# Transposing the prompt's attention probabilities by DMA instead of by TensorE

## The edit

Pn gets a second buffer. The sync engine issues one transposing DMA for each row tile, from Pn to PT, with a semaphore for each parity of the tile. TensorE's transposes and ScalarE's copies go. The first group of products moves from step 4 to step 5 on TensorE, and its gating on VectorE with it. The bias loads on the sync queue come behind the transposes.

```diff
--- before.py
+++ after.py
@@ -280,9 +280,11 @@
         biasS = sb("bias_s", [128, 6, 128], F32)
         area(K0 + 32768)
         Pf = [sb(f"Pf{i}", [128, 1024], F32) for i in range(2)]
-        Pn = sb("Pn", [128, 1024], BF16)
+        Pn = [sb("Pn0", [128, 1024], BF16)]
         PT = [sb(f"PT{i}", [128, 8, 512], BF16) for i in range(2)]
         assert place["at"] <= L2
+        area(L3)
+        Pn.append(sb("Pn1", [128, 1024], BF16))
 
         area(W0)
         vnb = [sb(f"vnb{i}", [128, 768], BF16) for i in range(2)]
@@ -718,14 +720,6 @@
                     ins.then_inc(S["xp_sc"], up("xp_sc", t, half))
                     held[b] = ("Pf", t, 2 * half + 1)
 
-            def xp_tr(t):
-                pe.wait_ge(S["Pn"], at("Pn", t))
-                free(f"T{t % 2}")
-                for i in range(8):
-                    ins = pe.transpose(out=T[t % 2][:, i * 128:(i + 1) * 128], in_=Pn[:, i * 128:(i + 1) * 128], identity=ident[:])
-                ins.then_inc(S["pp_tr"], up("pp_tr", t))
-                held[f"T{t % 2}"] = ("PT", t)
-
             def xp_out(g, h):
                 b = take(("xo", g, h))
                 for c in range(2):
@@ -737,15 +731,14 @@
                 f = share(FILL_X, 9, n)
                 if n < 8:
                     xp_scores(n)
-                fill(f[0:1])
-                if n >= 1:
-                    xp_tr(n - 1)
-                fill(f[1:])
-                if n == 4:
-                    pe.wait_ge(S["PT"], at("PT", 3))
+                fill(f)
+                if n == 5:
+                    for t in range(4):
+                        pe.wait_ge(S[f"PT{t % 2}"], at(f"PT{t % 2}", t))
                     for h in range(4):
                         xp_out(0, h)
-            pe.wait_ge(S["PT"], at("PT", 7))
+            for t in range(4, 8):
+                pe.wait_ge(S[f"PT{t % 2}"], at(f"PT{t % 2}", t))
             for h in range(4):
                 xp_out(1, h)
 
@@ -1032,11 +1025,6 @@
                     act.activation(out=Pf[t % 2][:, h * 256:(h + 1) * 256], in_=P[bank_of["xp", t, h // 2]][:, (h % 2) * 256:(h % 2 + 1) * 256],
                                    func=AF.Exp, scale=scale, bias=anb[:, t, h:h + 1], accum_out=asm[:, t, h:h + 1]).then_inc(S["Pf"], up("Pf", t, h))
 
-            def xp_rows(t):
-                act.wait_ge(S["pp_tr"], at("pp_tr", t))
-                act.copy(out=PT[t // 4][:, :, (t % 4) * 128:(t % 4 + 1) * 128], in_=T[t % 2][:].rearrange("p (i t) -> p i t", i=8)
-                         ).then_inc(S["PT"], up("PT", t))
-
             for n in range(9):
                 f = share(FILL_X, 9, n)
                 if n < 8:
@@ -1045,8 +1033,6 @@
                         act.wait_ge(S["xs_pv"], at("xs_pv", 15))
                     xp_exp(n)
                 silus(f)
-                if n >= 1:
-                    xp_rows(n - 1)
 
 
             for t in range(9):
@@ -1639,9 +1625,9 @@
             load_out(1)
             for t in range(8):
                 pool.wait_ge(S["ars"], at("ars", t))
-                if t:
-                    pool.wait_ge(S["pp_tr"], at("pp_tr", t - 1))
-                pool.tensor_tensor(out=Pn[:].rearrange("p (h n) -> p h n", h=4), in0=Pf[t % 2][:].rearrange("p (h n) -> p h n", h=4),
+                if t >= 2:
+                    pool.wait_ge(S[f"PT{t % 2}"], at(f"PT{t % 2}", t - 2))
+                pool.tensor_tensor(out=Pn[t % 2][:].rearrange("p (h n) -> p h n", h=4), in0=Pf[t % 2][:].rearrange("p (h n) -> p h n", h=4),
                                    in1=ars[:, t, :].unsqueeze(2).broadcast_to([128, 4, 256]), op=ALU.mult).then_inc(S["Pn"], up("Pn", t))
             pool.wait_ge(S["xp_pv"], at("xp_pv", 1, 3))
             load_out(2)
@@ -1724,6 +1710,12 @@
 
             sp.wait_ge(S["spo"], last("spo"))
             sp.dma_start(out=wv_b[:], in_=dr["a_vnorm_w"].partition_broadcast(128)).then_inc(S["wv"], up("wv", by=16))
+            for t in range(8):
+                sp.wait_ge(S["Pn"], at("Pn", t))
+                sp.dma_start_transpose(out=PT[t // 4][:, :, (t % 4) * 128:(t % 4 + 1) * 128], in_=Pn[t % 2][:]
+                                       ).then_inc(S[f"PT{t % 2}"], up(f"PT{t % 2}", t, by=16))
+            for t in (6, 7):
+                sp.wait_ge(S[f"PT{t % 2}"], at(f"PT{t % 2}", t))
             sp.wait_ge(S["xp_sc"], at("xp_sc", 7, 1))
             sp.dma_start(out=biasT[:], in_=dr["biasT"]).then_inc(S["bias"], up("bias", "t", by=16))
             sp.dma_start(out=biasS[:], in_=dr["biasS"]).then_inc(S["bias"], up("bias", "s", by=16))
```

## The program it belongs to

```python
def memory_attention(q, mk, mv):
    s = jnp.einsum('bthd,bnhd->bhtn', q, mk).astype(jnp.float32) * (HD_X ** -0.5)
    p = jax.nn.softmax(s, axis=-1)
    return jnp.einsum('bhtn,bnhd->bthd', p.astype(mv.dtype), mv)
...
    branches = jnp.concatenate([a_o * jax.nn.silu(a_g),
                                o_b * jax.nn.silu(b_g),
                                o_x * jax.nn.silu(x_g)], axis=-1)
    y = x + branches @ w_out
```

## The kernel as it stood

| | before |
|---|---|
| median of 3 runs | 685.2 us (683.76 to 689.03) |
| span of the profiled execution, slowest core | 690.7 us (cores 678.8 to 690.7) |
| mean granted TensorE clock, die 0, die 1 | 0.981, 0.980 |
| TensorE busy | 640.5 us (93%) |
| VectorE, ScalarE, GpSimd busy | 274.7, 219.6, 176.5 us (40, 32, 26%) |
| DMA queue of GpSimd | 44.17 MB, 46.0% of the 16 engines' span |
| DMA queue of the sync engine | 53.04 MB, 22.7% |
| chain that ended last | TensorE 74%, DMA 9%, ScalarE 4% |

### Its profile

One profiled execution on the slowest core, in us unless ns is written; L12 is line 12 of the kernel. 1 busy time (PEld: TensorE's weight loads), 2 busy tenths in 40 slices (PEclk: granted clock), 3 DMA queues, 4 the chain that ended last, 5 costly groups with the idle time before them and its releaser, 6 DMA issues.

```text
span 690.7 us, 12984 instructions; the slowest of 8 cores (678.8 to 690.7 us)
## 1 busy us (share of the span) xinstructions
PE 640.5 (93%) x4821; PEld 379.2 (55%) x4821; DVE 274.7 (40%) x510; ACT 219.6 (32%) x477; POOL 176.5 (26%) x261
## 2 busy tenths in 40 slices
PE   4788798999999999999899898999999999999995
PEld 2345655566666568555456565666655544444442
DVE  0466668744100202433134534246325563343334
ACT  3456566532114112211125434353412211111122
POOL 4634245430002223221044434162321100000001
PEclk8998889999999999999999999999999999999998
DMA  8993340599800898999955499399999423354333
GB/s 201 314 240 124 122 152 33 68 183 176 153 4 0 138 158 124 208 195 218 193 114 107 84 142 157 75 129 141 185 221 177 80 85 121 134 201 153 122 123 121
DMA packets 62093, 98.04 MB, mean 142 GB/s; under 512 B 2640, under 2 KB 47440, under 8 KB 57296
## 3 DMA queue, kind: packets, MB, share of 16 engines
q0 software_dynamic: 48528, 44.17, 46.0%
q1 hardware_dynamic: 13504, 53.04, 22.7%
HBM read 125.49 MB, written 15.89 MB: 205 GB/s over the span
## 4 chain that ended last, share of the span: by engine, by line
PE 74%; DMA 9%; ACT 4%; issue 4%; DVE 4%; POOL 3%; SPq 1%; DVEq 0%; ACTq 0%; POOLq 0%
PE P L343 31%; PE P L780 18%; PE P L349 15%; DMA ss<-S0f 4%; DMA S0f<-s 3%; DMA xf<-xpre 2%; PE P L478 2%; PE T L367 1%; PE P L399 1%; POOL x_tok L1450 1%; ACT xsb L808 1%; POOL xsb L1450 1%; PE P L763 1%; PE P L526 1%; DVE preT L1088 1%
## 5 line engine op out<-in xcount | busy, mean ns | idle before, releaser
L343 PE MATMUL P<-hT,W 128*128 128x384 bf16 x1392 | 238.1, 328 | 4.2 <-ACT branchT L871 3.9
L343 PEld LDWEIGHTS P<-hT,W 128*128 128x128 bf16 x1392 | 133.8, 98 | 93.2 <-issue 11.0
L780 PE MATMUL P<-wo,branchT 128*128 128x512 bf16 x576 | 124.7, 379 | 0.0
L349 PE MATMUL P<-W,hT 128*128 128x384 bf16 x576 | 95.2, 326 | 0.0
L780 PEld LDWEIGHTS P<-wo,branchT 128*128 128x128 bf16 x576 | 56.2, 98 | 67.7
L349 PEld LDWEIGHTS P<-W,hT 128*128 128x128 bf16 x576 | 55.7, 98 | 37.1 <-issue 0.2
L871 ACT ACTIVATE branchT<-P 128x384 bf16<-128x384 f32 x48 | 23.4, 490 | 103.4 <-PE P L343 97.5
L1397 DVE TENSOR_TENSOR ysl<-P,xres 128x512 f32<-128x512 f32 x36 | 24.9, 692 | 74.7 <-PE P L780 74.3
L1065 ACT ACTIVATE xres<-ysl 128x2048 f32<-128x2048 f32 x8 | 15.3, 1910 | 94.9 <-DVE ysl L1397 94.9
L1434 POOL DMA_DIRECT2D W<-w_in x14 | 16.5, 1182 | 64.5 <-PE P L343 51.5
L1439 POOL TENSOR_SCALAR nms<-nss 128x1 f32<-128x1 f32 x19 | 4.5, 238 | 102.5 <-ACT mxsb L808 43.7
(11 more groups left out here) (192 smaller groups left out, 802.3 us busy)
## 6 DMA issues: line engine op xcount, KB each, us to landing
W<-w_in POOLq DMA_DIRECT2D x13, 1536.0 KB, 21.6
xf<-xpre SPq DMA_DIRECT2D x8, 1024.0 KB, 19.1
xf<-xp SPq DMA_DIRECT2D x8, 1024.0 KB, 5.3
wo<-w_out POOLq DMA_DIRECT2D x4, 2048.0 KB, 43.7
xres<-xp SPq DMA_DIRECT2D x8, 1024.0 KB, 4.8
yp<-ysl SPq DMA_DIRECT2D x8, 1024.0 KB, 4.0
S0f<-s SPq DMA_DIRECT2D x16, 288.0 KB, 9.0
ss<-S0f SPq DMA_DIRECT2D x16, 288.0 KB, 8.4
```

The lines of the kernel that those rows point to most:

```text
L343: ins = pe.matmul(P[b][0:m, 0:n], lhsT=w[:, k, c0:c0 + m], rhs=act_T[:, k, t0:t0 + n], start=(k == 0), stop=(k == 15))
L349: ins = pe.matmul(P[b][:, 0:n], lhsT=act_T[:, k, t0:t0 + 128], rhs=w[:, k, c0:c0 + n], start=(k == 0), stop=(k == 15))
L780: ins = pe.matmul(P[b][:, 0:512], lhsT=branchT[:, k, t * 128:(t + 1) * 128], rhs=wo[q][:, k, :], start=(k == 0), stop=(k == 15))
```

## Timing with the edit

New time over old: 1.0216, so slower.

| | before | after |
|---|---|---|
| median of four runs | 685.2 us (683.76 to 689.03) | 702.65 us (701.99 to 703.03, and one of 761.58) |
| ratio, 95% interval | | 1.0216 (1.015 to 1.0281) |
| span of the profiled execution | 690.7 us (cores 678.8 to 690.7) | 701.0 us (cores 688.6 to 701.0) |
| mean granted clock, die 0, die 1 | 0.981, 0.980 | 0.974, 0.971 |
| TensorE busy | 640.5 us | 639.8 us |

A forecast was written before the change was run, and what follows sets the result against it. TensorE was taken as the bound: 3.6 us gained from the transposes, about 3 us given back waiting for a last transfer of 7 us, hence 685.5 us, as good as unchanged, with a range of 680 to 712 us.

The forecast's parts named there:

- likeliest case: Whole kernel: 685.5 us, as good as unchanged; a time within 1% of the kernel before was given 0.56.
- TensorE is the bound, and the eight rows of transposes are worth 3.6 us: Around the change TensorE is nine tenths or more busy; 64 transposes leave it, 0.45 us per row, 3.6 us gained.
- ScalarE's eight copies are worth nothing: Eight copies of 1.0 us leave ScalarE, which waits for TensorE in this stage, so they gain nothing.
- The last transfer can hide 4.3 us, the others need one done per step: Rows 0 to 6 hide at one per step of about 5.4 us; the last has 4.3 us before its product.
- The transfer takes 6 to 8 us: Each row's 256 KB on the sync queue: 5 us by bytes, 6 to 8 us with a transpose's smaller pieces.
- faster, same or slower: Kernel time against before: faster by over 1% 0.04, within 1% 0.56, slower by over 1% 0.40.
- The strongest way to the other side: Small pieces alternate with the weight load, some 9 us per transfer, pacing the stage; about 710 us; slower by over 1%: 0.40.

## Looking back

### Why the prediction was right about the risk and wrong in its likeliest case

**The main cause.** The 256 KB of each row tile travel as 1056 packets, 1024 of them of 256 B, and each packet takes a turn with one of the weight load that fills the DMA engines in this stage: in 11 us the transposes moved 1874 packets and the load 1868. A transfer that lands in 3.1 us on free engines takes 13.1 us beside the load. Part of the 13.1 us is spent behind the transfer ahead in the same queue, since two are under way at a time. They come one in 6.9 us where TensorE needs one in 5.6, so TensorE waits twice, 4.2 to 7.9 us each time, and the granted clock falls to 0.50 in the waits. With the weight loads taken out, the stage of the prompt's attention took 53.5 to 53.7 us on every core; with them 67.0 to 72.7; before the change 57.1. With a plain copy in the same small pieces in place of the transpose the kernel took 1.0228 of the time before, with the transposes 1.0216. With the same bytes copied in pieces of 2 KB beside the same load it took 1.0025. So it is neither the transposing nor the bytes nor the two buffers by themselves, but small packets beside a saturating load.

**TensorE is the bound, and the eight rows of transposes are worth 3.6 us: right.** With the transposes, the copies and the transfers all left out the stage fell from 57.12 to 53.54 us, 3.58, and the kernel to 0.9948 of its time. Reading the cost of a row off the start of the next matmul (0.45 us), and not off the mean of 219 ns for each of 64 transposes, gave this.

**ScalarE's eight copies are worth nothing: right.** In the same run the stage fell by 3.58 us and no more, and the transposes account for all of it.

**The last transfer can hide 4.3 us, the others need one done per step: right as a condition.** With the plain copy in 2 KB pieces (7.4 us to landing, no backlog) the first group waited for nothing and the second for 2.0 to 3.2 us, close to 7.4 - 4.3 = 3.1. The step itself is 5.6 us, not the 5.4 of the prediction.

**The transfer takes 6 to 8 us: wrong, and this is the step that failed.** It was scaled by bytes from plain transfers nearby, with 1 or 2 us added for smaller pieces. The transfers of the sync queue around there have packets of 4 KB in the mean (6.46 MB in 1600 packets in 420 to 580 us of the kernel before). Measured: 13.1 us. The account by packets: beside the load the queue got some 185 packets per us in 457 to 461 us, where the load's packets had 0.77 KB, and 137 in 488 to 498, where they had 1.0 KB; the mean is 150 (8448 packets in 56.5 us). So 1056 packets need 5.7 to 7.7 us of transfer, with a start some 4.3 us after the issue and the rest of the transfer ahead in the same queue before it. The transfer alone then takes more than a step of 5.6 us. The load's own rate stands in the trace of the kernel before: 135 to 193 packets per us in each 10 us of 450 to 500. 7 us for the estimate gave 685.5 us as the likeliest time; 702.65 us were measured. The range of 680 to 712 us held it, and faster, same or slower had been given 0.04, 0.56 and 0.40, so the outcome that came was not the one thought likeliest.

**The strongest way to the other side: its mechanism is what happened.** It named small pieces that take turns with the weight load and pace the stage, at 9 us each and 710 us for the kernel. The pace was 6.9 us, and the stage took 70.5 us in the mean, 13.3 more than before. It was the better forecast, and the prediction gave it too little weight.

**A term that was missing: the clock.** The wait was priced at its own length. The granted clock was 1.00 in 460 to 470 us, ahead of the first wait, and 0.50 in 484 to 488, behind it. The 16 products behind the two waits took 7.14 us in place of 3.78, at 1.2 GHz; that is 3.4 of the 15.6 us on the slowest core. A wait of the predicted length would have cost less of it: behind the 2.0 to 3.2 us of the copy in 2 KB pieces six of eight cores ran their products at the full speed, and two took 2.45 and 2.70 us. The Trainium skill, "TensorE: Matmul & The Clock Gate", in the part on the clock gate, has two levels of the clock, 1.2 and 2.4 GHz. The windows of the kernel after agree, with 1.00 and 0.50.

**Equal turns, and the speed of transposing.** The load and the transposes moved 1868 and 1874 packets in the same 11 us. The Trainium skill, "DMA: Bandwidth & Descriptors", section "Queues, rings and completion order", has each DMA engine go round between the queues that have work, a packet at a time, where a packet can hold several descriptors. The equal counts of this trace agree; whether its packets are the same units is not shown. A transpose landed in 13.1 us, a plain copy in pieces of the same size in 12.8 us, and one in pieces of 2 KB in 7.4 us. "Advanced Engine Details and Errata", section "X-Bar Transpose (TRN2)", of the Trainium skill holds transposing DMAs to be as fast as regular ones. The runs agree where the pieces are the same size, and not against larger pieces.

**What is not settled.** Which part of the 4.3 us before the first packet is the queue and which the engines was not tried, nor were more than two Pn buffers beside the load. By the trace they had little to win on the slowest core, where the gaps of over 0.3 us between the starts of the transposes' packets come to 1.6 us of 56.5; no run shows it. Why the stage took 67.0 us on one core and 72.7 us on another is not known. The copy in 2 KB pieces took 0.77% more than the kernel without any transfer, about 5 us, of which the stage shows 3.0; the other 2 us or so lie within the intervals of the two ratios and are not explained.

### What to carry to other kernels

Price a DMA that is to stand in for an engine's work by its count of packets and by what else is in the DMA engines at that moment, not by its bytes: beside the saturating load of this case, a packet of 0.25 KB cost a turn as one of 0.77 KB did. Then compare the pace with the step of the engine that bounds the stage, and the latency of the last one with the work that can cover it. If TensorE has to wait for several microseconds (here 4.2 us and more), add the matmuls behind the wait at half the clock.

### What the hardware showed that was not expected

- Beside the load a queue of 0.25 KB packets and one of 0.77 KB packets got equal counts of turns; the small one moved 0.47 MB where the other moved 1.43. The load lost next to nothing by it: it moved 0.14 MB per us before the change (7.73 MB in 450 to 505 us of core 2) and 0.14 MB per us beside the transposes (7.16 MB in 457 to 508 us of core 6).
- The first packet of a transfer left 1.1 us after the issue on free engines and about 4.3 us after it beside the load, also for large pieces.
- The time of the stage spread from 67.0 to 72.7 us over the cores, while before, and in both runs in which TensorE waited for no transfer, it was the same to 0.2 us. The kernel's time is that of its slowest core, so the spread is paid for as well; its cause was not looked into.
